# A down product's second half placed beside its first, with PSUM banks reassigned, and one weight load issued earlier

## The edit

The down matrix of expert 5 of each layer is issued as soon as the embedding products are done; that of expert 4 still waits for the gather. On TensorE, the second down half of a pair runs right behind the first, ahead of `gate_up(1)`, and no longer behind it. For this the two halves have a PSUM bank each (7 and 6), the transposed rows go into the upper half of bank 5, and the wait of a down half is for the eviction of the same half one pair earlier. ScalarE and VectorE evict both halves before they take up the hidden rows of `gate_up(1)`. At the end of a layer one scatter half runs ahead of the last transposes.

```diff
@@ -37,6 +37,7 @@
 PV_BANKS = (4, 7)
 SB_BANKS = (3, 6, 5, 4)
 EMB_BANKS = (0, 1, 2, 7)
+DOWN_BANKS = (7, 6)
 PLE = 256
 GATES = ((0, 0, 512, 4), (0, 512, 512, 5), (1, 0, 512, 6), (1, 512, 384, 7), (1, 896, 128, 4))
 EPS = 1e-6
@@ -555,9 +556,9 @@
                 for m in range(2):
                     load_expert(layer, 4 + m, 4 + m, (0, 1))
                 sp.wait_ge(sem("ple_emb_done"), 4 * layer + 4)
+                load_expert(layer, 5, 5, (2,))
                 sp.wait_ge(sem("gather_done"), KT * (layer + 1))
-                for m in range(2):
-                    load_expert(layer, 4 + m, 4 + m, (2,))
+                load_expert(layer, 4, 4, (2,))
                 load_experts(layer)
                 load_chunk(f"pg{layer}.0")
                 load_chunk(f"pg{layer}.1")
@@ -961,15 +962,15 @@
                 def turned_out(turned):
 
                     act.wait_ge(sem("tr_done"), turned)
-                    act.activation(hr, bank[6][:, 0:256], ACT.Copy).then_inc(sem("hr_ready"), 1)
-
-                def rows_high(a, x, summed, done, read, b=7):
+                    act.activation(hr, bank[5][:, FE:2 * FE], ACT.Copy).then_inc(sem("hr_ready"), 1)
+
+                def rows_high(a, x, summed, done, read):
 
                     act.wait_ge(sem("row_w_ready"), summed)
                     act.wait_ge(sem("down_done"), done)
                     if read is not None:
                         act.wait_ge(sem("scat_done"), read)
-                    act.activation(y_high[:, a, :], bank[b][:, :], ACT.Copy, scale=row_w[:, x:x + 1]
+                    act.activation(y_high[:, a, :], bank[DOWN_BANKS[a]][:, :], ACT.Copy, scale=row_w[:, x:x + 1]
                                    ).then_inc(sem("high_ready"), 1)
 
                 q0 = NE // 2 * layer
@@ -984,23 +985,22 @@
                         x = (q - 1) % 2
                         turned_out(q)
                         rows_high(0, x, q, 2 * q - 1, 2 * q - 3 if q > 1 else None)
+                        rows_high(1, x, q, 2 * q, 2 * q - 2 if q > 1 else None)
                     gate_silu(1, 2 * q + 2, 2 * q if q else None)
                     row_sum(q % 2, q + 1)
-                    if q > q0:
-                        rows_high(1, x, q, 2 * q, 2 * q - 2 if q > 1 else None)
                 with act.Fori(1, NE // RING // 2) as i:
                     for b in range(4):
                         q, x = q0 + b, (b - 1) % 2
                         gate_silu(0, i * 8 + (2 * q + 1), i * 8 + (2 * q - 1))
                         turned_out(i * 4 + q)
                         rows_high(0, x, i * 4 + q, i * 8 + (2 * q - 1), i * 8 + (2 * q - 3))
+                        rows_high(1, x, i * 4 + q, i * 8 + 2 * q, i * 8 + (2 * q - 2))
                         gate_silu(1, i * 8 + (2 * q + 2), i * 8 + 2 * q)
                         row_sum(b % 2, i * 4 + (q + 1))
-                        rows_high(1, x, i * 4 + q, i * 8 + 2 * q, i * 8 + (2 * q - 2))
                 end = q0 + NE // 2
                 turned_out(end)
                 rows_high(0, 1, end, 2 * end - 1, 2 * end - 3)
-                rows_high(1, 1, end, 2 * end, 2 * end - 2, b=4)
+                rows_high(1, 1, end, 2 * end, 2 * end - 2)
 
                 flag = act.value_load(over_i[0:1, 0:1], min_val=0, max_val=1)
                 with act.If(flag > 0):
@@ -1510,18 +1510,18 @@
 
                     pe.wait_ge(sem("hh_ready"), q1 * 2)
                     for j in range(2):
-                        ins = pe.transpose(bank[6][:, P * j:P * j + P], hh[:, j:FE:2], ident[:, :])
+                        ins = pe.transpose(bank[5][:, FE + P * j:FE + P * j + P], hh[:, j:FE:2], ident[:, :])
                     ins.then_inc(sem("tr_done"), 1)
 
-                def down_half(a, b, g, q1, fills, spare=False):
+                def down_half(a, g, q1, fills):
 
                     if a == 0:
                         for x in range(2):
                             pe.wait_ge(sem(f"expert_d{2 * g + x}"), fills * 16)
                         pe.wait_ge(sem("hr_ready"), q1)
-                    if not spare:
-                        pe.wait_ge(sem("low_ready"), q1 * 2 + (a - 2))
-                    dst = bank[4 if spare and a else 7]
+                    if not isinstance(q1, int) or q1 * 2 + a > 3:
+                        pe.wait_ge(sem("low_ready"), q1 * 2 + (a - 3))
+                    dst = bank[DOWN_BANKS[a]]
                     for j in range(2):
                         for x in range(2):
                             w = d_slot(2 * g + x).rearrange("p (j d) -> p j d", j=2)
@@ -1550,9 +1550,9 @@
                     turn_pair(q + q0)
                     scatter_half(0, b, q + (q0 - 1))
                     scatter_half(1, b, q + (q0 - 1))
-                    down_half(0, 1 - b, before, q + q0, fills_before)
+                    down_half(0, before, q + q0, fills_before)
+                    down_half(1, before, q + q0, fills_before)
                     gate_up(1, g, e1 + 1, fills, e1 - 1)
-                    down_half(1, 1 - b, before, q + q0, fills_before)
 
                 def fill(q):
 
@@ -1570,19 +1570,18 @@
                         if b > 1:
                             for a in range(2):
                                 scatter_half(a, b % 2, q - 1, first=(b == 2))
-                        down_half(0, (b - 1) % 2, (g - 1) % RING_PAIRS, q, fill(b - 1), q == 1)
+                        down_half(0, (g - 1) % RING_PAIRS, q, fill(b - 1))
+                        down_half(1, (g - 1) % RING_PAIRS, q, fill(b - 1))
                     gate_up(1, g, 2 * q + 2, fill(b), 2 * q if q else None)
-                    if b:
-                        down_half(1, (b - 1) % 2, (g - 1) % RING_PAIRS, q, fill(b - 1))
                 with pe.Fori(0, 2) as i:
                     for j in range(4, 10):
                         expert_pair(i * 6 + j, j % RING_PAIRS, j % 2, i * 2 + fill(j), i * 2 + fill(j - 1))
                 end, g = q0 + PAIRS, (PAIRS - 1) % RING_PAIRS
+                scatter_half(0, 0, end - 1)
                 turn_pair(end)
-                scatter_half(0, 0, end - 1)
                 scatter_half(1, 0, end - 1)
-                down_half(0, 1, g, end, fill(PAIRS - 1))
-                down_half(1, 1, g, end, fill(PAIRS - 1), spare=True)
+                down_half(0, g, end, fill(PAIRS - 1))
+                down_half(1, g, end, fill(PAIRS - 1))
                 scatter_half(0, 1, end, last=True)
                 scatter_half(1, 1, end, last=True)
 
@@ -2079,12 +2078,12 @@
                     dve.tensor_tensor(hh[o, :], bank[4 + x][o, 0:FE], sg[o, :], ALU.mult
                                       ).then_inc(sem("hh_ready"), 1)
 
-                def rows_low(a, x, high, read, b=7):
+                def rows_low(a, x, high, read):
 
                     dve.wait_ge(sem("high_ready"), high)
                     if read is not None:
                         dve.wait_ge(sem("scat_done"), read)
-                    dve.scalar_tensor_tensor(out=y_low[a], in0=bank[b][:, :], scalar=row_w[:, x:x + 1],
+                    dve.scalar_tensor_tensor(out=y_low[a], in0=bank[DOWN_BANKS[a]][:, :], scalar=row_w[:, x:x + 1],
                                              in1=y_high[:, a, :].bitcast(F32), op0=ALU.mult, op1=ALU.subtract
                                              ).then_inc(sem("low_ready"), 1)
 
@@ -2099,9 +2098,8 @@
                     pair_rows(b % 2, slice(b, b + 1), q if q else None, 2 * q - 2 if q > 1 else None, 2 * q)
                     if b:
                         rows_low(0, x, 2 * q - 1, 2 * q - 3 if q > 1 else None)
+                        rows_low(1, x, 2 * q, 2 * q - 2 if q > 1 else None)
                     hidden(1, 2 * q + 2)
-                    if b:
-                        rows_low(1, x, 2 * q, 2 * q - 2 if q > 1 else None)
                 with dve.Fori(1, NE // RING // 2) as i:
                     for b in range(4):
                         q, x = q0 + b, (b - 1) % 2
@@ -2109,11 +2107,11 @@
                         hidden(0, i * 8 + (2 * q + 1))
                         pair_rows(b % 2, bass.ds(i * 4 + b, 1), i * 4 + q, i * 8 + (2 * q - 2), i * 8 + 2 * q)
                         rows_low(0, x, i * 8 + (2 * q - 1), i * 8 + (2 * q - 3))
+                        rows_low(1, x, i * 8 + 2 * q, i * 8 + (2 * q - 2))
                         hidden(1, i * 8 + (2 * q + 2))
-                        rows_low(1, x, i * 8 + 2 * q, i * 8 + (2 * q - 2))
                 end = q0 + NE // 2
                 rows_low(0, 1, 2 * end - 1, 2 * end - 3)
-                rows_low(1, 1, 2 * end, 2 * end - 2, b=4)
+                rows_low(1, 1, 2 * end, 2 * end - 2)
                 flag = dve.value_load(over_i[0:1, 0:1], min_val=0, max_val=1)
                 with dve.If(flag > 0):
 
```

## The program it belongs to

```python
def hierarchical_moe(xn, w_group, b_group, w_expert, b_expert, w_gate, w_up, w_down):
...
    gp, gidx = lax.top_k(gprob, 1)
...
    ev, eidx = lax.top_k(elog_sel, MOE_TOP_K)
    ew = jax.nn.softmax(ev, axis=-1) * gp
...
    for gi in range(MOE_GROUPS):
        cw = combine[:, gi * MOE_EXPERTS_PER_GROUP:(gi + 1) * MOE_EXPERTS_PER_GROUP]
        hg = jnp.einsum("td,edf->tef", xf, w_gate[gi])
        hu = jnp.einsum("td,edf->tef", xf, w_up[gi])
        hh = jax.nn.silu(hg) * hu * cw[:, :, None]
        y = y + jnp.einsum("tef,efd->td", hh, w_down[gi])
    return y.reshape(b_, s_, d_)
...
    for i in range(DEPTH):
...
        h = h + hierarchical_moe(rms_norm(h, moe_norm[i]), moe_w_group[i], moe_b_group[i], moe_w_expert[i],
                                 moe_b_expert[i], moe_w_gate[i], moe_w_up[i], moe_w_down[i]).astype(h.dtype)
        gate = jax.nn.sigmoid((rms_norm(h, ple_norm[i]) @ ple_w_gate[i]).astype(jnp.float32))
        emb = (p[i] @ ple_w_proj[i]).astype(jnp.float32)
        h = h + (gate * emb).astype(h.dtype)
```

## The kernel as it stood

| what | value |
|---|---|
| median of 3 runs | 902.86 us (897.0 to 902.91) |
| profiled execution: its time; its span | 898.36 us; 896.7 us |
| PE busy over the span | 859.4 us (96%) |
| DMA while the experts of a layer run (320 to 360 us) | share 1.01, 421 GB/s |
| PE idle, waiting for expert weights, 275 to 840 us | 6.8 us in five waits, longest 1.9 us |
| PE busy from 800 to 844 us (end of layer 1's experts) | 39.66 of 44.00 us |
| one SiLU of a half pair (ACT L952), one product (DVE L2079) | 379 ns, 422 ns |
| copy of the transposed rows (ACT L964) | PE waits 0.56 us for it once, at 284.28 us |
| two scatter halves (PE L1539), as the chain shows them | 1.85 us |
| mean granted TensorE clock | 0.99 |

### Its profile

The page is one execution under the profiler, slowest core; times in us unless marked ns, Lnnn a source line. Parts: engine busy times, 40 slices in busy tenths (PEclk is TensorE's granted clock), DMA queues, the critical chain, the costliest instruction groups (busy, mean ns, idle before and its releaser), DMA issues.

```text
span 896.7 us, 13833 instructions
## 1 busy us (share of the span) xinstructions
PE 859.4 (96%) x5049; PEld 556.3 (62%) x5049; DVE 388.5 (43%) x917; ACT 278.4 (31%) x567; POOL 97.3 (11%) x179
## 2 busy tenths in 40 slices
PE   8999999999999999999989989999999999998896
PEld 5798889565466555555545478855665555554543
DVE  3585868462375323332323233653742333233234
ACT  3335253532063222222212135632422212221221
POOL 6000000000001010101001002440111001100000
PEclk9999999999999999999999989999999999999999
DMA  9835200422297999999999973212499999999931
GB/s 316 302 104 188 95 1 1 153 94 95 92 377 325 420 421 421 421 421 421 422 423 365 423 305 111 78 60 75 162 422 419 421 421 420 421 421 422 413 129 48
DMA packets 60149, 247.69 MB, mean 276 GB/s; under 512 B 10720, under 2 KB 19648, under 8 KB 35392
## 3 DMA queue, kind: packets, MB, share of 16 engines
q1 hardware_dynamic: 60096, 246.98, 68.9%
HBM read 245.92 MB, written 1.05 MB: 275 GB/s over the span
## 4 chain that ended last, share of the span: by engine, by line
PE 75%; DMA 6%; DVE 6%; SPq 5%; ACT 4%; issue 2%; POOL 0%; DVEq 0%; POOLq 0%; ACTq 0%
PE bank L1505 19%; PE bank L1528 10%; PE bank L1076 8%; PE bank L1106 7%; DMA moe_w<-in_moe_w_up_dram 6%; PE bank L1539 4%; SPq L480 3%; PE bank L1372 3%; PE bank L1119 3%; PE bank L1283 3%; PE bank L1362 2%; PE bank L1224 2%; PE bank L1200 2%; SPq L482 2%; PE bank L1471 2%
## 5 line engine op out<-in xcount | busy, mean ns | idle before, releaser
L1505 PE MATMUL bank<-moe_w,scr 128*64 128x256 f32 x1344 | 152.2, 379 | 4.9 <-DMA moe_w<-in_moe_w_up_dram 4.9
L1505 PEld LDWEIGHTS bank<-moe_w,scr 128*64 128x64 f32 x1344 | 98.5, 137 | 68.4 <-issue 26.8
L2079 DVE TENSOR_TENSOR scr<-bank,scr 64x256 f32<-64x256 f32 x64 | 27.0, 422 | 154.7 <-ACT scr L952 95.2
L1106 PE MATMUL bank<-xT,wring 128*128 128x256 f32 x384 | 92.4, 381 | 0.4 <-DVE moe_w L1723 0.4
L972 ACT ACTIVATE xh_part<-bank,row_w 128x512 fp32r<-128x512 f32 x64 | 44.0, 688 | 135.1 <-PE bank L1528 115.4
L1528 PE MATMUL bank<-moe_w,scr 128*64 128x512 f32 x352 | 83.9, 598 | 1.2 <-ACT scr L964 1.2
L706 POOL COPY scr<-region 128x512 f32 x64 | 39.8, 623 | 368.8 <-PE bank L1505 331.4
L952 ACT ACTIVATE scr<-bank 64x256 f32<-64x256 f32 x64 | 24.3, 379 | 176.2 <-PE bank L1505 176.2
L1505 PE MATMUL bank<-wring,scr 128*64 128x256 f32 x640 | 72.7, 379 | 3.8 <-DMA wring<-in_moe_w_up_dram 3.8
L1106 PEld LDWEIGHTS bank<-xT,wring 128*128 128x128 f32 x384 | 68.8, 190 | 8.7 <-issue 1.2
L1505 PEld LDWEIGHTS bank<-wring,scr 128*64 128x64 f32 x640 | 47.7, 137 | 34.1 <-issue 14.6
(11 more groups left out here) (313 smaller groups left out, 1228.8 us busy)
## 6 DMA issues: line engine op xcount, KB each, us to landing
moe_w<-in_moe_w_gate_dram SPq DMA_DIRECT2D x44, 1024.0 KB, 17.3
moe_w<-in_moe_w_up_dram SPq DMA_DIRECT2D x44, 1024.0 KB, 19.4
moe_w<-in_moe_w_down_dram SPq DMA_DIRECT2D x44, 1024.0 KB, 18.4
wring<-in_moe_w_gate_dram SPq DMA_DIRECT2D x20, 1024.0 KB, 19.3
wring<-in_moe_w_up_dram SPq DMA_DIRECT2D x20, 1024.0 KB, 21.4
xT<-in_moe_w_down_dram SPq DMA_DIRECT2D x10, 1024.0 KB, 17.4
wring<-in_moe_w_down_dram SPq DMA_DIRECT2D x10, 1024.0 KB, 19.5
wring<-in_gdn_w_in_dram SPq DMA_DIRECT2D x8, 1024.0 KB, 11.7
```

Source lines behind the costliest of these rows:

```text
L1106: ins = pe.matmul(bank[j % 2][:, 0:T], chunk(source)[:, k, col:col + P], xT[:, k, :], start=(k == 0), stop=(k == KT - 1))
L1505: ins = pe.matmul(bank[4 + x][o:o + 64, 0:FE], rows, w[:, a, k, :], start=(k == 0), stop=(k == KT - 1), skip_group_check=True)
L2079: dve.tensor_tensor(hh[o, :], bank[4 + x][o, 0:FE], sg[o, :], ALU.mult).then_inc(sem("hh_ready"), 1)
```

## Timing with the edit

The edit saved 0.54% of the run time.

The kernel after takes 895.15 us (median of 20), the kernel before 901.0 us on the same chips; the ratio is 0.9946, 95% interval 0.9928 to 0.9963, that is 4.9 us less (3.3 to 6.5; the two medians stand 5.85 us apart). The profiled execution took 895.23 us, its span is 893.5 us.

A forecast was written before the change was run, and what follows sets the result against it. Each layer's experts were taken as bound by the weight-load stream's start plus TensorE's work behind its last wait. Savings of 1.4 + 1.5 + 2 x 1.9 = 6.7 us (0.7%) gave 896 us, range 889 to 902.

The forecast's parts named there:

- What bounds a layer: Experts of a layer: they end by when the hole-free load stream starts, plus TensorE's work behind its last wait; DMA 421 GB/s.
- The end of a layer: Last gate_up to last down product: 8.2 us becomes an estimated 6.3 us, saving 1.9 us a layer.
- The start of a layer: Start of each layer's experts: the load stream begins earlier, by 1.4 us in layer 0 and 1.5 us in layer 1.
- hole of 1 us: Behind expert 4's down matrix: engines idle from about 276.2 to 277.3, so not the full 2.5 us is saved.
- The down matrices issued sooner by the new order: Loading queue: earlier down halves free their slots before the queue runs dry; no size given.
- Adding up both layers: Whole kernel: both layers' savings summed, 1.4 + 1.5 + 2 x 1.9 = 6.7 us, 0.7%.
- The slower case: Each pair: bank 5 transposes or second SiLU hold TensorE over 2.5 us; about 915 us; over 1% slower 0.04.

## Looking back

### Why the prediction came out as it did

The prediction was 896 us, 6.7 us or 0.7% less, within 1%; measured were 895.15 us and 4.9 us less (3.3 to 6.5). That the 896 us lie so near is in part luck: they count from 902.86 us, the median of three runs, and twenty runs of the same kernel gave 901.0. The main cause of the gain is the new order, a pair's second down half run right behind the first: it shortens each layer's end by 2.2 us. With the shared key and value weights loaded earlier, so that no wait between the layers hides it, the order alone took the kernel from 898.91 to 892.7 us, the early load of expert 5's down matrix alone to 900.07, both together to 890.51.

**What bounds a layer: right.** It said that the experts end by when the stream of loads starts, plus what TensorE has left behind its last wait. The DMA engines carry 421 to 422 GB/s in the middle of both kernels, and the last gate_up waits for its weights in both, 1.92 us before and 0.41 us after.

**The end of a layer, 1.9 us saved: right, and a little small.** From the last gate_up to the last down product it was 8.2 us before and 5.96 us after; with the order alone, both down matrices still behind the gather, the whole stretch of the experts was 2.15 and 2.16 us shorter in the two layers. The second down half fills time in which TensorE waited for weights anyway, and one scatter half stands over the SiLU and product that the transposes need.

**The start of a layer, 1.4 and 1.5 us: right in layer 1, too large in layer 0.** The prediction let the stream of loads start 1.4 us sooner, the 2.5 us of a matrix less a new hole of 1 us behind the lone down matrix. What it mis-sized is the holes. A megabyte moved ahead of the gather is 2.49 us of stream. In layer 1 the engines lost 1.03 us more than before, which leaves 1.46; the early load on top of the order gave 1.45 us there (202.56 for 204.01). In layer 0 they lost 1.83 us more, in two places, 4 and 10 us behind the first gate_up (164 and 258 GB/s for 2 us each, or about 1.2 and 0.8 us at 421 GB/s, an estimate), which leaves 0.66; it gave 0.65 (203.30 for 203.95). With the key and value weights loaded earlier it gave 0.91 us in layer 0 and 1.23 in layer 1. So the hole of 1 us was nearly right, and the second place is the term that the prediction put at nothing: the gate and up matrices there were issued at 281.23 us, some 2 us ahead of the drop in rate at 283.3 us, and the engines still ran low.

The Trainium skill ("DMA: Bandwidth & Descriptors", Latency and other measured facts) puts the first byte of a load from this queue, whose descriptors the hardware writes, at about 0.6 us behind its issue. With the full rate from that byte on, the 2 us that began 0.3 us behind the issue would have run at some 360 GB/s (an estimate from that figure and 421 GB/s). Here the rate was 164 GB/s, so the trace shows a dearer restart, and the measurement decides.

**The down matrices issued sooner by the new order: right, and more than a detail.** The prediction gave it one sentence: the earlier down halves free their slots before the queue runs dry. Without the new order the early load showed no gain: alone it took 902.21 us (0.9997 of before, 0.9973 to 1.002). The next pair's down matrices were then issued 19.6 us behind the first gate_up, and the rate fell for a third time, to 340 GB/s; with the new order they were issued 16.2 us behind it, without a third fall. The lost DMA time was 4.12 and 3.93 us in the two layers with the old order, 3.52 and 2.70 with the new.

**Adding up both layers: the step that failed.** The sum took the two layers' gains as independent and let layer 0's run through to the end. It doesn't. The key and value weights that open layer 1 stand in the same stream, behind layer 0's last experts, two gate chunks, the router weights and four experts of layer 1. They land when the stream gets there, at 524.1 us, and in the kernel before TensorE came to them just then (524.19). So a TensorE that arrives 2.86 us sooner waits 2.60 us. The clock, granted at 1.2 GHz of its 2.4 after 3.50 us in which TensorE waited for a norm, stays there longer: 0.50 from 520 to 528 us, against 0.50 from 520 to 522 and 0.70 from 522 to 524 where the wait is gone. Layer 0's 2.80 us became 0.3 us. With these weights loaded 2 MB sooner the wait was gone and the kernel took 890.51 us, 4.6 us under the kernel after. Only what moves the stream itself can carry past this point; the shorter end of layer 0 does not.

**The slower case: not seen.** It was that transposes into bank 5, or the SiLU behind both evictions, hold TensorE by over 2.5 us a pair. They cost nothing that shows: a pair in the middle takes about 12.8 us on TensorE in both kernels (gate_up at 289.29, 302.07 and 314.84 us in the chain after, at 286.78, 299.56 and 312.33 us before), where the loads of a pair take 14.9.

What stays open: in the kernel before, the earlier load of key and value gave 3.1 us (1.0 to 5.0) by the timed runs, though its trace shows no wait for them. Its runs had a mean granted clock of 0.9929 against 0.9892; by the 0.70 us that go with 0.001 among the runs of the kernel before, that is about 2.6 us (an estimate), but why the clock was higher is not shown. The new order alone, with the wait in place, was timed at 4.4 us less (2.6 to 6.2), where its experts gain 2.15 and 2.16 us and the wait takes layer 0's back. Here the clock (0.9906) would give about 1 us by the same estimate, and about 1 us stays without a cause.

### What to carry over

Two gains on one path add only if nothing between them is set by something else: follow the saved time past the stage in which it arises to the next load that must land, and ask when that load will be there. A transfer moved into idle time pays only so far as the next ones are issued early enough to keep the engines full; here a change of TensorE's order, which frees a buffer sooner, decided that. Where the last wait of a stage is for a load, put into it whatever is ready, since work done in that wait costs nothing: here 1.72 us of a down half shortened a wait of 1.92 us to 0.41.

### What the runs showed of the hardware

A queue that runs nearly empty is slow to fill: loads issued some 2 us ahead of the drop still left 258 GB/s over 2 us (274 in the kernel with the early load alone), while the kernel before, with a megabyte more in the queue, held 418 GB/s. An early load of 2.49 us opened 2.4 us of such holes when done alone.

Here a wait behind an idle stretch cost more than itself. TensorE had stood idle for 3.50 us, and its clock was at 1.2 GHz when it came to the 2.60 us wait for the key and value weights. Without that wait the stretch around it was 3.83 us shorter, not 2.60; the granted clock from 520 to 532 us was 0.65 with the wait and 0.87 without it.

The mean granted clock tells much of how far runs of one kernel lie apart: among 29 runs of the kernel before (897.63 to 908.67 us, clock 0.995 to 0.983) 0.001 of it goes with 0.70 us.
